# Moving the state product, the score products and their masks within the chunk loop of an RWKV-7 mixer

**Trace summary.** The page is one execution under the profiler, slowest core; times in us unless marked ns, Lnnn a source line. Parts: engine busy times, 40 slices in busy tenths (PEclk is TensorE's granted clock), DMA queues, the critical chain, the costliest instruction groups (busy, mean ns, idle before and its releaser), DMA issues.

```text
span 2340.0 us, 50918 instructions
## 1 busy us (share of the span) xinstructions
PE 2226.6 (95%) x22812; PEld 1892.4 (81%) x22812; DVE 1112.3 (48%) x1471; ACT 789.2 (34%) x1347; POOL 584.3 (25%) x676
## 2 busy tenths in 40 slices
PE   7999999789699998999999999999999999999997
PEld 6888887678489974778888888888888668888886
DVE  5433327875666654563342274333264546533323
ACT  4333314752133321353332153333232434433320
POOL 2111014577133210441111151110144105211103
PEclk9999999989799996999999999999999779999998
DMA  4332311311000000323233113323214001332311
GB/s 156 127 109 104 124 62 49 109 66 37 1 4 4 4 38 18 128 96 108 91 113 123 55 57 126 109 104 125 80 55 116 2 24 68 109 109 94 147 50 37
DMA packets 28954, 183.42 MB, mean 78 GB/s; under 512 B 3217, under 2 KB 8145, under 8 KB 9793
## 3 DMA queue, kind: packets, MB, share of 16 engines
q1 hardware_dynamic: 27888, 178.79, 21.5%
q0 software_dynamic: 848, 1.37, 0.3%
HBM read 174.31 MB, written 4.30 MB: 76 GB/s over the span
## 4 chain that ended last, share of the span: by engine, by line
PE 86%; DVE 7%; POOL 3%; ACT 3%; issue 1%; DMA 0%; SPq 0%; POOLq 0%; ACTq 0%; DVEq 0%
PE psum L287 68%; PE psum L1503 5%; POOL h L347 1%; PE psum L1494 1%; PE psum L311 1%; PE psum L2279 1%; PE psum L2278 1%; PE psum L1835 1%; PE psum L362 1%; PE psum L2265 1%; PE psum L1527 1%; POOL x L398 1%; PE psum L1837 1%; DVE arena L339 1%; PE psum L2110 1%
## 5 line engine op out<-in xcount | busy, mean ns | idle before, releaser
L287 PE MATMUL psum<-x,split 128*128 128x256 f16 (+2 forms) x5424 | 619.8, 276 | 10.3 <-POOL x L398 6.4
L287 PEld LDWEIGHTS psum<-x,split 128*128 128x128 f16 (+1 forms) x5424 | 531.9, 98 | 93.4 <-issue 10.6
L695 POOL TENSOR_TENSOR arena<-arena 128x256 f16<-128x256 f32 (+1 forms) x176 | 120.2, 683 | 771.4 <-ACT arena L544 771.4
L287 PE MATMUL psum<-x,split_more 128*128 128x256 f16 (+1 forms) x2688 | 310.5, 277 | 1.5 <-DVE x L2377 1.5
L287 PEld LDWEIGHTS psum<-x,split_more 128*128 128x128 f16 x2688 | 264.8, 99 | 41.3 <-issue 1.9
L287 PE MATMUL psum<-arena,split 128*128 128x256 f16 (+2 forms) x2448 | 281.0, 277 | 4.0 <-ACT arena L1209 4.0
L287 PE MATMUL psum<-x,arena 128*128 128x256 f16 (+1 forms) x2400 | 275.3, 276 | 0.3 <-POOL x L932 0.2
L287 PEld LDWEIGHTS psum<-arena,split 128*128 128x128 f16 (+1 forms) x2448 | 242.0, 99 | 41.2 <-ACT arena L1209 4.7
L262 DVE SCALAR_TENSOR_TENSOR split<-stage,split 128x2048 f16<-128x2048 f32 (+2 forms) x77 | 191.8, 2491 | 161.3 <-ACT split L256 161.3
L287 PEld LDWEIGHTS psum<-x,arena 128*128 128x128 f16 x2400 | 235.6, 98 | 34.6 <-POOL x L932 0.9
L622 DVE SCALAR_TENSOR_TENSOR arena<-psum,arena 128x256 f32<-128x256 f32 (+1 forms) x176 | 75.5, 429 | 320.8 <-ACT arena L538 316.2
(11 more groups left out here) (218 smaller groups left out, 2758.9 us busy)
## 6 DMA issues: line engine op xcount, KB each, us to landing
stage<-in_w_gu SPq DMA_DIRECT2D x88, 1024.0 KB, 4.9
stage<-in_w_down SPq DMA_DIRECT2D x32, 1408.0 KB, 6.0
stage<-in_w_rkv SPq DMA_DIRECT2D x12, 1024.0 KB, 4.8
stage<-in_w_out SPq DMA_DIRECT2D x4, 1024.0 KB, 4.7
stage<-in_w_q SPq DMA_DIRECT2D x4, 1024.0 KB, 4.7
stage<-in_w_o SPq DMA_DIRECT2D x4, 1024.0 KB, 6.1
h_spill<-h SPq DMA_DIRECT2D x1, 2112.0 KB, 8.9
h<-h_spill SPq DMA_DIRECT2D x1, 2112.0 KB, 10.8
```

The costliest lines, as they stand in the source:

```text
L287: last = pe.matmul(o, wt(wp, k), xs(xp, k), start=(k == 0 and wp == 0 and xp == 0), stop=(k == tiles - 1 and wp == 1))
L695: e.tensor_tensor(hid[s][:, 1, m, 0:n], hid32[:, no % 2, 0:n], hid[s][:, 0, m, 0:n], ALU.subtract).then_inc(hid_lo, 1)
```

**Timings so far.**

| | before |
|---|---|
| median of 3 runs | 2343.89 us (2342.01 to 2344.0) |
| the profiled execution: time, span | 2342.01 us, 2340.0 us |
| TensorE busy (matmul) | 2226.6 us, 95% |
| VectorE busy | 1112.3 us, 48% |
| ScalarE busy | 789.2 us, 34% |
| GpSimd busy | 584.3 us, 25% |
| chain that ended last, by engine | PE 86%, DVE 7%, POOL 3%, ACT 3%, issue 1% |

**Task.**

```python
def step(S, inp):
    r_t, w_t, k_t, v_t, a_t, b_t = inp
    sa = jnp.einsum('bhij,bhj->bhi', S, a_t)
    S = S * w_t[:, :, None, :] + sa[..., None] * b_t[:, :, None, :] + v_t[..., None] * k_t[:, :, None, :]
    return S, jnp.einsum('bhij,bhj->bhi', S, r_t)
```

**Patch.** On TensorE, `state_r(n)` at the end of iteration n becomes `state_r(i)` between `up(2)` and `across(2)` of the next one, with `state_r(LAST)` behind the loop; its wait on the K masks of the next chunk becomes one on those of its own. `across(2)` no longer waits for the last sums of the chunk before. `scores_a(m)` moves from before `across(4)` to behind the turn of Kt, ahead of `up(5)`. ScalarE copies R behind `copy_u(2)` of the next iteration. On VectorE the A masks go behind `grow(4)`, the K masks behind `grow(5)`, and `start(m)` behind `grow(6)`. No operation is added or taken away.

```diff
--- before.py
+++ after.py
@@ -1556,8 +1556,6 @@
                 def across(l, n):
                     for f in range(2):
                         after(e, l_act, f"U{l}_{f}", n)
-                        if l == 2:
-                            after(e, l_dve, f"T6_{f}" if n > 1 else f"T4_{f}", n - 1)
                         if l < 6:
                             last = product(bank("T", f), f, (U, XT[n % 2]))
                         else:
@@ -1566,7 +1564,7 @@
 
                 def state_r(i):
                     for f in range(2):
-                        after(e, i_dve, f"K{f}", min(i + 1, LAST))
+                        after(e, i_dve, f"K{f}", i)
                         after(e, s_dve, f"ST{f}", i - 1)
                         after(e, l_act, "Vt", i)
                         held_state = [(first(ar[i % 2]), ST[i % 2])] if i else []
@@ -1600,6 +1598,8 @@
                 for n in range(NRC):
                     i, m = n - 1, n + 1
                     up(2, n)
+                    if i >= 0:
+                        state_r(i)
                     across(2, n)
                     if i >= 0:
                         state_sa(i)
@@ -1615,21 +1615,20 @@
                         after(e, i_dve, "K1", 0)
                     turn("Vt", chunk(v_all, n), n)
                     turn("Bt", bn[n % 2], n)
-                    if m < NRC:
-                        scores_a(m)
                     across(4, n)
                     after(e, l_act, "Vt", n)
                     turn("Kt", kt[n % 2], n)
+                    if m < NRC:
+                        scores_a(m)
                     if n:
                         up(5, n)
                     if m < NRC:
                         scores_k(m)
                     if n:
                         across(5, n)
-                    state_r(n)
-                    if n:
                         up(6, n)
                         across(6, n)
+                state_r(LAST)
                 state_sa(LAST)
                 state_y(LAST)
 
@@ -1675,6 +1674,8 @@
                 for n in range(NRC):
                     i, m = n - 1, n + 1
                     copy_u(2, n)
+                    if i >= 0:
+                        copy_state("R", R, i)
                     if m < NRC:
                         decays(m)
                     if i >= 0:
@@ -1690,9 +1691,8 @@
                     turned("Kt", Kt, n)
                     if n:
                         copy_u(5, n)
-                    copy_state("R", R, n)
-                    if n:
                         copy_u(6, n)
+                copy_state("R", R, LAST)
                 copy_state("SA", SA, LAST)
                 copy_state("Y", chunk(y_all, LAST), LAST)
 
@@ -1776,17 +1776,17 @@
                         state(i)
                     if m < NRC:
                         decay_operands(m)
+                    grow(4, n)
                     if m < NRC:
                         masked("A", bs, m)
-                    grow(4, n)
+                    if n:
+                        grow(5, n)
                     if m < NRC:
                         masked("K", ks, m)
                     if n:
-                        grow(5, n)
+                        grow(6, n)
                     if m < NRC:
                         start(m)
-                    if n:
-                        grow(6, n)
 
             def pool(e):
                 for m in range(NRC):
```

**Estimate beforehand.** The prediction took the loop as bound by TensorE's order: +1.9 us in each of seven steady chunks gives 13 us, plus about 1 us for first and last, so 14 us on 2343.9: 2358 us, between 2350 and 2365.

**Effect.** The kernel now needs 1.1% more time.

The kernel after takes 2368.07 us (median of 4 runs, 2366.23 to 2370.53) against 2343.92 us before (2342.01 to 2344.0): a ratio of 1.0106, 95% interval 1.0088 to 1.0124, slower by 24.15 us. The profiled execution took 2368.07 us with a span of 2365.9 us. TensorE is busy for 2236.7 us (10.1 more), VectorE for 1112.4, ScalarE for 789.7 and GpSimd for 584.2 us, so the work of the three others did not grow.

A forecast was written before the change was run, and what follows sets the result against it.

The forecast's parts named there:

- the sum: Steady chunk of the loop: +0.6 + 1.9 - 0.2 - 0.4 = +1.9 us, giving 13 us over seven chunks.
- the ends: First and last chunk of the loop, where `up(6)` also stands bare: about 1 us together.
- That the loop is bound by TensorE's order, and that no matmul is removed: Chunk loop: TensorE busy 23.68 of 24.30 us; no matmul deleted, so only idle time can be gained.
- `up(2)` comes 0.6 us later: Next chunk's `up(2)`: near 756.85 instead of 756.23, its `start(m)` transpose following K masks and level-6 sums on VectorE.
- `state_r`, 1.9 us, now stands in the open: After `up(2)`: `state_r` no longer hides the transposes between `across(5)` and `up(6)`, adding 1.9 us per chunk.
- 0.2 and 0.4 us come back elsewhere: Per chunk at most: 0.2 us before `across(2)`, hidden by `state_r`; 0.4 us at `across(4)`, freed from the A masks.
- The strongest way to the other side: Pauses at `across(6)`, `up(5)`, `across(2)` cost today: eight chunks lose 0.6 us and about 1 more, 2336 us; faster 0.05.

**Why the prediction was too low.**

The prediction was 2358 us, between 2350 and 2365, from a sum of 1.9 us for each of seven steady chunks and about 1 us for the two ends; the kernel took 2368.07 us. Direction and place were right; the sum lacked one term, the clock, and had another, the ends, too small.

**The main cause.** The new order opens pauses in TensorE's work around level 6, and the change pays for them twice: once in order and waits, and once in the clock, which falls behind them. A steady chunk grew by 3.03 us, from 24.30 to 27.33. With extra products in the pauses, the same order and a clock of 1.00, it took 25.86 us, so 1.56 us are order and waits and 1.47 us are the clock. The waits come from two moves. `start(m)`, the transposes that `up(2)` of the next chunk needs, now stands behind the sums of level 6, so TensorE waits 1.21 us for it in each steady chunk; and `state_r` has left the pause ahead of `up(6)`. Behind the pauses the granted clock of TensorE falls from 1.00 to 0.50, from 2.4 to 1.2 GHz, for about 3.3 us in every steady chunk. Of the two moves `start(m)` costs more: the kernel before with it alone moved took 2361.84 us and with `state_r` alone moved 2357.88 us, both against 2343.53, and the kernel after with it alone put back took 2354.08 against 2368.07 us, 14.0 of the 24.15. The two single costs, 18.3 and 14.4 us, do not add up to 24.15, since either move alone already brings most of the falls of the clock, six and five in seven chunks, and since the moves of `scores_a` and the masks, in neither, give back 0.33 us a chunk.

**That the loop is bound by TensorE's order, and that no matmul is removed.** Right. VectorE's and ScalarE's busy times are all but unchanged (1112.4 against 1112.3 us, 789.7 against 789.2), and the loop took all of the increase (222.6 to 248.3 us).

**`up(2)` comes 0.6 us later, counted from `across(5)`, since the sums and K masks now stand ahead of its transpose.** Right in kind, too large: from the start of `across(5)` to that of `up(2)` it took 5.01 us before and takes 5.20 after, 0.2 more. I had let VectorE finish the K masks at about 1.5 us after the last level-5 transpose; it took 1.2, and the sums began right behind them.

**`state_r`, 1.9 us, now stands in the open; 0.2 and 0.4 us come back elsewhere.** Right. From `across(4)` to `across(5)`, with the 1.75 us of `scores_a` taken off that now lie inside, the stretch went from 4.85 to 4.54 us, so 0.3 came back there. From `up(2)` to `state_sa`, where `state_r` (1.87 us) now lies, it is 3.08 us before and 4.71 in the kernel after with all its pauses filled, 1.63 more, so 0.24 came back there. The sum of the chunk at full clock was 1.56 us, against the 1.9 predicted: with extra products in all the pauses, which held the clock at 1.00 and changed nothing in the order, the chunk took 25.86 us against 24.30.

**The missing term: the clock.** The step that failed is that the sum let every matmul keep its duration. I took `up(2)` and `state_r` at the length that they had at a clock of 1.00. After the change `up(2)` took 1.98 us instead of 1.15. Two neighbouring chunks of one kernel, with `start(m)` put back, show the price by itself: 24.62 us at a clock of 1.00 and 26.16 us at 0.93, with the same idle time. In the kernel after, each of the seven steady chunks had the fall. Filling all the pauses took 9.7 us off the loop and 5.9 us off the kernel; the two differ since the stages outside the loop, whose code is the same, came out 4.1 us longer in that run. The 9.7 us are also less than the clock cost there: the extra products behind the last `across(6)` fill no pause and add about 1.2 us, and one chunk took 0.7 us longer than the others. With these added, the eight falls that went away come to an estimate of 11.6 us of the loop's 25.7, about 1.45 each; a ninth, in chunk 1, stayed. The Trainium skill, "TensorE: Matmul & The Clock Gate", section "HAM oscillation — how this bites in real kernels", describes such a loop: a wait for a transfer between bursts of matmuls lowers the clock, and the next burst starts cold each time. This trace agrees in the clock of 0.50 at the start of each steady chunk. It differs in the waits, which the page puts at 3 to 5 us: here they are on VectorE and ScalarE, the longest is 1.21 us, and with `start(m)` put back the clock still fell in three of seven steady chunks, behind waits of at most 0.5 us.

**The ends cost about 1 us together.** Too small. What stands outside the six chunks between `up(2)` of chunk 2 and of chunk 8 grew by 7.6 us; one of the prediction's seven steady chunks (3.0 us) is in that, so the ends cost about 4.5. The first stretch grew by 2.7 us. Up to `up(2)` of chunk 1 it is 0.7 us longer: there TensorE now waits 3.0 us for GpSimd, whose level-2 matrix comes after the A masks, and `scores_a` was moved back by 1.86 us of turns and products; most of this wait only takes the place of `state_r` and of 1.0 us of other waits.

```profile
PE psum L1503 <- POOL split L1801: 3.0, 1, 3.0
```

This is the answer on TensorE's waits of the kernel after between 655 and 670 us; that of before has no wait for GpSimd there. Chunk 1 itself took 25.20 us instead of 23.17, with a clock of 0.50 from about 664.1 to 667.5 where it was 1.00 before. The last stretch grew by 4.8 us: the pauses around `up(6)` stand bare, `state_r(LAST)` is no longer hidden, and the clock falls twice, at its start and again in `state_r(LAST)`:

```profile
851.98:855.30 3.32, 3.32 (x62) 3.32 (x64) 0.27 (x1) 0.77 (x2) 0.68 (x1) 0.50 0.03 5
855.30:875.80 20.50, 19.39 (x649) 18.81 (x648) 9.07 (x24) 7.38 (x19) 0.00 (x0) 1.00 0.02 4
875.80:879.20 3.40, 3.40 (x70) 3.40 (x67) 0.00 (x0) 1.15 (x3) 0.00 (x0) 0.51 0.00 0
```

With all the pauses filled both falls were gone and the last stretch was 1.5 us shorter than in the kernel after, although the products behind `across(6)` add about 1.2 there. So some 2.7 of its 4.8 us, an estimate, are the clock.

**The strongest way to the other side, 2336 us.** The other outcome that the prediction named was that VectorE keeps ahead everywhere and each chunk loses its 0.6 us without a matmul in flight. It did not happen. Even with the clock held and `start(m)` put back, the kernel took 2350.13 us, and a chunk 24.63 us against 24.30: the remaining moves together bring nothing. Within them `state_r` costs 0.65 us a chunk at full clock (24.95 with it alone moved), and what `scores_a` and the masks give back is half of that.

What stays open is how the loop's falls depend on the exact pauses. With only `state_r` moved, five of seven chunks had one, with only `start(m)` moved six, with the whole change less `start(m)` three, and with the whole change and only its last pause filled five.

**What to carry to other kernels.**

Ahead of an operation on which the next burst of matmuls waits, do not put work whose result is needed only later: four small sums and two masks ahead of one transpose made TensorE wait 1.2 us a chunk here. When a reordering opens pauses in a stretch where TensorE has so far kept a clock of 1.00, do not carry over the durations of the matmuls behind them: give a fall of the clock a term of its own, here 1.5 us each time against 1.2 us for the longest pause itself. Filling one pause settles little about the clock when the others around it stay (here five falls in seven chunks instead of seven, and no time won); fill them all, and read the clock column in stretches of a microsecond.

**What the runs showed of the hardware that was not expected.**

The granted clock fell although the longest pause of TensorE was about half a microsecond. In the kernel with `start(m)` put back, TensorE's waits in the chunk of 24.62 us, at whose end they stand and behind which the clock fell, were these:

```profile
PE psum L1518 <- DVE split L1744: 0.9, 2, 0.5
PE psum L1515 <- ACT split L1656: 0.3, 1, 0.3
```

The columns are total, times and longest. Three pauses, 1.2 us in all, together with the thin 32x32 products between them, were followed, about 1 us into `up(2)`, by some 3.4 us at 0.50. The chunk of 26.16 us ends with the same waits, to the tenth, and no fall followed them, so equal code gives chunks of 24.62 and 26.16 us. Why one set of pauses is followed by a fall and the next is not stays open. Extra 64x64 products that fill the pauses kept the clock at 1.00 in all seven steady chunks. The runs also showed how far unchanged code moves: the loop began between 632.7 and 636.1 us in the eight profiles, with the same instructions ahead of it.
